# A streaming encoder layer on eight cores: the second group's input projection moved from the main list to the feed-forward's list

### Which function is being tuned?

```python
def reference(...):
    xp, xs = x_prompt, x_sample                     # (1, 16384, 1024) and (8, 16, 1024)
    # 1. mixer: band attention (8 heads x 64, chunks c-8..c) beside a gated depthwise convolution
    q, k, v, u = in_proj(rms_norm(xp, g_mix_pre[l]), w_in[l])     # w_in (1024, 2560): q k v ga gb
    a = band_attn_prompt(q, k, v, att_rel_bias[l])
    c = conv_branch(u_ext, w_dw[l], b_dw[l], conv_ln_g[l], conv_ln_b[l])   # u = ga * sigmoid(gb)
    xp = xp + rms_norm(merge_out(a, c, g_attn_out[l], g_conv_out[l], w_out[l]), g_mix_post[l])
    # 2. memory attention: 4 heads x 256 into 256 memory tokens
    mk, mv = mem_kv(mem_prompt, g_mem_kv[l], w_mem_k[l], w_mem_v[l])
    xp = xp + rms_norm(mem_attn(rms_norm(xp, g_mem_pre[l]), mk, mv, w_mem_q[l], w_mem_o[l]), g_mem_post[l])
    # 3. feed-forward 1024 -> 4096 -> 1024 with squared ReLU
    xp = xp + rms_norm(sq_relu_mlp(rms_norm(xp, g_ffn_pre[l]), w_ffn_up[l], w_ffn_down[l]), g_ffn_post[l])
    # the same for xs, with cached keys, values, conv rows and memory keys and values
```

### Which lines change?

One projection in another list, in other banks, with other turns.

The 26 steps of group 1's input projection leave the main list and stand in FILL behind the memory keys and values and ahead of group 0's feed-forward, with the gate's second half (`ga`) at the end. They take their PSUM from the three PB banks. ScalarE and VectorE get waits on the last readers of the buffers that these steps write, and the first wait of the convolution's eviction is on `ga` in place of `v`. The turns of all engines are new from there on.

```diff
+EARLY = 1
+def early_steps():
+    steps = in_proj([EARLY])
+    gate = [x for x in steps if x[0] in ("ush", "ga", "usp")]
+    return [x for x in steps if x not in gate] + gate

-        for n, x in enumerate(in_proj([g])):
+        for n, x in enumerate(in_proj([g]) if g > EARLY else []):
             steps += [x]

 def fill_steps():
-    steps = memory_kv()
+    steps = memory_kv() + early_steps()

 TURNS = {                                   # PE, where the lists part
-    ... (0, 8), (1, 10), (0, 3), (1, 5), (0, 126), (3, 2), (0, 13), ...
+    ... (1, 10), (0, 3), (1, 5), (0, 76), (3, 1), (0, 3), (3, 1), (0, 4), (3, 1), (0, 2), (3, 1),
+    (0, 2), (3, 1), (0, 3), (3, 1), (0, 9), (3, 1), (0, 2), (3, 2), (0, 5), (3, 2), (0, 3), (3, 4), (0, 2),
+    (3, 12), (0, 9), (3, 3), ...

+        projected = lambda g: PB if g == EARLY else PA
             # TensorE: q, k, v, gb, ga, as here for q
-                out = PA.take(pe, sig, ("q", g, oc), (("qo", g, oc), 0), among=3)
+                out = projected(g).take(pe, sig, ("q", g, oc), (("qo", g, oc), 0), among=3)
             # ScalarE: q, k, v, gb
+                if g == EARLY:
+                    act.wait_ge(*at("mS_ps", g - 1, 3, 1))          # q
+                    act.wait_ge(*at("S_ps", g - 1, 3, 1, 4))        # k
+                    act.wait_ge(*at("PV_ps", g - 1, 3, 1))          # v
+                    act.wait_ge(*at("mO_ps", g - 1, 3, 1))          # gb
             # VectorE, eviction of the convolution
-                dve.wait_ge(*at("v_ps", g, GROUPS[g].nt - 1))
+                dve.wait_ge(*at(*(("ga_ps", g, 3) if g == EARLY else ("v_ps", g, GROUPS[g].nt - 1))))
```

More of the change, by code:

```diff
@@ L320 @@
     "PE": [(0, 113), (1, 2), (0, 4), (1, 2), (0, 1), (3, 1), (0, 1), (3, 1), (0, 1), (1, 3), (0, 1), (3, 1), (0, 1),
[26 rows of a table removed]
-    "ACT": [(0, 119), (3, 1), (0, 3), (3, 3), (0, 3), (3, 1), (0, 6), (3, 1), (0, 1), (3, 1), (0, 2), (3, 1), (0, 8),
[20 rows of a table removed]
-    "DVE": [(0, 56), (1, 1), (0, 34), (1, 1), (0, 22), (1, 2), (0, 5), (1, 10), (0, 12), (1, 3), (0, 6), (1, 1),
[19 rows of a table removed]
[28 rows of a table added]
+    "ACT": [(0, 118), (3, 1), (0, 1), (3, 1), (0, 2), (3, 1), (0, 3), (3, 1), (0, 1), (3, 1), (0, 8), (3, 2), (0, 3),
[21 rows of a table added]
+    "DVE": [(0, 41), (1, 1), (0, 15), (1, 1), (0, 56), (1, 1), (0, 2), (1, 1), (0, 3), (1, 10), (0, 12), (1, 3),
[22 rows of a table added]
 }
@@ L459 @@
 STAGING = {s: n % 2 for n, s in enumerate(x for x in MAIN if x[0] in ("px", "xr"))}
+EARLY_STEPS = set(early_steps())
 class Signals:
@@ L484, in named @@
             return name + "_halo"
+        if (step, *key) in EARLY_STEPS:
+            return name + "_early"
         if name in PER_STAGING:
@@ L861, in k @@
                 pe.wait_ge(*at("xT", g, GROUPS[g].nt - 1, 0))
-                out = PA.take(pe, sig, ("k", g, oc), (("k", g, oc), 0), among=3)
+                out = projected(g).take(pe, sig, ("k", g, oc), (("k", g, oc), 0), among=3)
                 feature_major(w, xn0(g), GROUPS[g].n, oc, out).then_inc(*up("k_ps", g, oc))
@@ L871, in v @@
                 w = block(g, "v")
-                out = PA.take(pe, sig, ("v", g, ti), (("vt" if GROUPS[g].last else "v", g, ti), 0), among=3)
+                out = projected(g).take(pe, sig, ("v", g, ti), (("vt" if GROUPS[g].last else "v", g, ti), 0), among=3)
                 token_major(w, xn0(g), ti * 128, rows(g), out).then_inc(*up("v_ps", g, ti))
@@ L877, in gb @@
                 pe.wait_ge(*at("xT", g, GROUPS[g].nt - 1, 0))
-                out = PA.take(pe, sig, ("gb", g, oc), (("gb", g, oc), 0))
+                out = projected(g).take(pe, sig, ("gb", g, oc), (("gb", g, oc), 0))
                 feature_major(w, xn0(g), GROUPS[g].nc, oc, out, GROUPS[g].c0).then_inc(*up("gb_ps", g, oc))
@@ L882, in ga @@
                 w = block(g, "ga")
-                out = PA.take(pe, sig, ("ga", g, oc), (("u32" if GROUPS[g].last else "u", g, oc), 0))
+                out = projected(g).take(pe, sig, ("ga", g, oc), (("u32" if GROUPS[g].last else "u", g, oc), 0))
                 feature_major(w, xn0(g), GROUPS[g].nc, oc, out, GROUPS[g].c0).then_inc(*up("ga_ps", g, oc))
@@ L1122, in q @@
                 act.wait_ge(*at("q_ps", g, oc))
-                activation(out=qT(g)[:, 2 * oc, 0:n], in_=PA.of["q", g, oc][:, 0:n], func=AF.Identity,
+                if g == EARLY:
+                    act.wait_ge(*at("mS_ps", g - 1, 3, 1))
+                activation(out=qT(g)[:, 2 * oc, 0:n], in_=projected(g).of["q", g, oc][:, 0:n], func=AF.Identity,
                            scale=head[:, 0:1]).then_inc(*up("q", g, oc))
@@ L1127, in k @@
                 act.wait_ge(*at("k_ps", g, oc))
-                src = PA.of["k", g, oc]
+                if g == EARLY:
+                    act.wait_ge(*at("S_ps", g - 1, 3, 1, 4))
+                src = projected(g).of["k", g, oc]
                 if smp(g):
@@ L1144, in v @@
                 act.wait_ge(*at("v_ps", g, ti))
+                if g == EARLY:
+                    act.wait_ge(*at("PV_ps", g - 1, 3, 1))
                 to = VRs[0:16, 4, :, 0:64] if smp(g) else VR[:, (GROUPS[g].T0 + ti) % 8, :, 0:64]
@@ L1147, in v @@
                     act.wait_ge(*at("vrs"))
-                activation(out=to, in_=PA.of["v", g, ti][0:r, :].rearrange("p (h d) -> p h d", h=8),
+                activation(out=to, in_=projected(g).of["v", g, ti][0:r, :].rearrange("p (h d) -> p h d", h=8),
                            func=AF.Copy).then_inc(*up("v", g, ti))
@@ L1154, in gb @@
                 act.wait_ge(*at("gb_ps", g, oc))
-                activation(out=s, in_=PA.of["gb", g, oc][:, 0:n], func=AF.Exp, scale=-1.0).then_inc(*up("gb", g, oc, i=0))
+                if g == EARLY:
+                    act.wait_ge(*at("mO_ps", g - 1, 3, 1))
+                activation(out=s, in_=projected(g).of["gb", g, oc][:, 0:n], func=AF.Exp, scale=-1.0).then_inc(*up("gb", g, oc, i=0))
                 act.wait_ge(*at("gb", g, oc, i=0))
@@ L1387, in v1 @@
                 dve.wait_ge(*at("v_ps", g, ti))
+                if g == EARLY:
+                    dve.wait_ge(*at("PV_ps", g - 1, 3, 1))
                 dve.wait_ge(*at("d_more", i=2))
@@ L1399, in vt @@
                     dve.wait_ge(*stored("vt", g, ti))
-                copy(out=stage("vt", g, ti)[0:r, :], in_=PA.of["v", g, ti][0:r, :]).then_inc(*up("vt", g, ti))
+                copy(out=stage("vt", g, ti)[0:r, :], in_=projected(g).of["v", g, ti][0:r, :]).then_inc(*up("vt", g, ti))
             def ush(g):
@@ L1407, in ga @@
                 n = GROUPS[g].nc
-                src, s = PA.of["ga", g, oc][:, 0:n], gate(g)[:, oc, 0:n]
+                src, s = projected(g).of["ga", g, oc][:, 0:n], gate(g)[:, oc, 0:n]
                 dve.wait_ge(*at("ga_ps", g, oc))
@@ L1421, in q @@
                 dve.wait_ge(*at("q", g, oc))
-                ts(out=qT(g)[:, 2 * oc + 1, 0:n], in0=PA.of["q", g, oc][:, 0:n], scalar1=head[:, 1:2], scalar2=None,
+                ts(out=qT(g)[:, 2 * oc + 1, 0:n], in0=projected(g).of["q", g, oc][:, 0:n], scalar1=head[:, 1:2], scalar2=None,
                    op0=ALU.mult).then_inc(*up("qo", g, oc))
@@ L1426, in u32_ @@
                 n, tail = GROUPS[g].n, nq_tail(g)
-                tt(out=utail(g)[:, oc, :], in0=PA.of["ga", g, oc][:, n - tail:n],
+                tt(out=utail(g)[:, oc, :], in0=projected(g).of["ga", g, oc][:, n - tail:n],
                    in1=gate(g)[:, oc, n - tail:n], op=ALU.mult).then_inc(*up("u32", g, oc))
```

### What does the profiler show before the change?

How to read it: one execution, slowest core, us unless ns; L and a number is a source line. 1 busy time by engine, 2 the same in 40 slices (tenths; PEclk the granted TensorE clock), 3 DMA queues, 4 the chain that set the end, 5 groups by cost and what they waited for, 6 DMA issues and landing times.

```text
span 1313.2 us, 20595 instructions; the slowest of 8 cores (1290.8 to 1313.2 us)
## 1 busy us (share of the span) xinstructions
PE 1090.2 (83%) x6748; PEld 538.9 (41%) x6748; DVE 585.3 (45%) x835; ACT 770.9 (59%) x1608; POOL 105.6 (8%) x126
## 2 busy tenths in 40 slices
PE   4859866756987699989989799999787899977895
PEld 2335532333454344434454344444453344433342
DVE  1344865335257543314288542354486514241124
ACT  5564786576368668633378866754388755352333
POOL 2020000000000010100100011101000101110100
PEclk9959966888998799989999889999898999998898
DMA  9999641553993569599989869799984697999982
GB/s 189 181 137 129 115 81 48 74 103 83 165 189 56 85 87 158 98 161 162 157 145 193 137 101 174 134 162 203 222 203 62 106 159 128 154 201 209 141 131 97
DMA packets 153544, 181.22 MB, mean 138 GB/s; under 512 B 20610, under 2 KB 138288, under 8 KB 153408
## 3 DMA queue, kind: packets, MB, share of 16 engines
q0 software_dynamic: 122048, 119.73, 66.0%
q1 hardware_dynamic: 31392, 60.17, 15.7%
HBM read 276.21 MB, written 23.33 MB: 228 GB/s over the span
## 4 chain that ended last, share of the span: by engine, by line
PE 52%; ACT 17%; DMA 15%; issue 9%; DVE 6%; ACTq 1%; another core or an unknown queue 0%; POOL 0%; DVEq 0%; POOLq 0%; SPq 0%
PE p_PB L1033 13%; PE p_PB L787 12%; PE p_PA L787 10%; PE p_PA L793 9%; DMA s_ring<-wdn 6%; DMA s_ring<-wup 4%; DMA s_ring<-w_in 3%; PE p_PA L907 2%; ACT s_P L1181 2%; ACT s_junk L1085 2%; ACT s_junk L1266 2%; PE p_PA L946 1%; PE p_PT L850 1%; ACT s_tCB L1300 1%; ACT s_xnb L1092 1%
## 5 line engine op out<-in xcount | busy, mean ns | idle before, releaser
L787 PE MATMUL p_PB<-s_hnB,s_ring 128*128 128x512 bf16 (+1 forms) x1088 | 252.8, 387 | 14.1 <-DMA s_ring<-wup 12.0
L1033 PE MATMUL p_PB<-s_ring,s_hid 128*128 128x512 bf16 x1024 | 239.3, 390 | 14.6 <-DMA s_ring<-wdn 8.3
L787 PE MATMUL p_PA<-s_UV,s_ring 128*128 128x512 bf16 x768 | 174.9, 389 | 2.8 <-DVE s_UV L1376 1.5
L1599 DVE TENSOR_TENSOR s_acc<-s_acc,p_PB 128x512 f32<-128x512 f32 x96 | 65.2, 687 | 245.3 <-PE p_PB L1033 245.3
L787 PEld LDWEIGHTS p_PB<-s_hnB,s_ring 128*128 128x128 bf16 x1088 | 106.9, 101 | 139.9 <-issue 36.3
L1033 PEld LDWEIGHTS p_PB<-s_ring,s_hid 128*128 128x128 bf16 x1024 | 101.1, 100 | 140.9 <-issue 32.3
L1300 ACT ACTIVATE s_tCB<-p_PB 128x512 f32<-128x512 f32 (+1 forms) x160 | 81.7, 510 | 125.6 <-PE p_PB L787 122.4
L793 PE MATMUL p_PA<-s_ring,s_mixT 128*128 128x512 bf16 x512 | 120.5, 393 | 4.9 <-DVE s_xt L1580 3.0
L787 PEld LDWEIGHTS p_PA<-s_UV,s_ring 128*128 128x128 bf16 x768 | 76.1, 100 | 97.5 <-issue 12.8
L1474 DVE TENSOR_TENSOR s_slab<-s_same,s_wph 128x1152 bf16<-128x1152 bf16 x64 | 84.9, 1351 | 39.4 <-PE p_PA L946 39.2
L850 PE MATMUL p_PT<-s_idb,s_xnb 128*128 128x128 bf16 (+1 forms) x456 | 38.3, 232 | 63.0 <-ACT s_xnb L1092 34.8
(11 more groups left out here) (221 smaller groups left out, 1381.3 us busy)
## 6 DMA issues: line engine op xcount, KB each, us to landing
s_ring<-wup POOLq DMA_DIRECT2D x32, 1024.0 KB, 19.5
s_ring<-wdn POOLq DMA_DIRECT2D x32, 1024.0 KB, 18.3
s_ring<-w_in POOLq DMA_DIRECT2D x20, 1024.0 KB, 17.9
s_xt<-xh SPq DMA_DIRECT2D x16, 512.0 KB, 11.6
s_ring<-w_out POOLq DMA_DIRECT2D x8, 1024.0 KB, 13.3
s_ring<-wq POOLq DMA_DIRECT2D x8, 1024.0 KB, 11.4
s_ring<-wo POOLq DMA_DIRECT2D x8, 1024.0 KB, 14.0
y<-s_xt SPq DMA_DIRECT2D x16, 512.0 KB, 6.5
```

The lines of the kernel that those rows point to most:

```text
L787: m = mm(out[:, 0:n], lhsT=w[:, kc, oc * 128:(oc + 1) * 128], rhs=src[:, kc, c0:c0 + n], start=(kc == 0), stop=(kc == 7))
L1033: m = mm(out[0:r, :], lhsT=hidden(g)[:, (8 * c + kc) % 12, ti * 128:ti * 128 + r], rhs=w[:, kc, :], start=(kc == 0), stop=(kc == 7))
L1599: tt(out=a, in0=a, in1=PB.of["dn", g, c, half, ti][0:r, :], op=ALU.add).then_inc(*up("acc", g, c, half, ti))
```

### What were the times without the change?

| | |
|---|---|
| time, median of 3 runs | 1302.27 us (1298.1 to 1305.67) |
| profiled execution | 1314.28 us; span of its slowest core 1313.2 us |
| spans of the eight cores | 1290.8 to 1313.2 us |
| TensorE (PE) matmuls busy | 1090.2 us, 83% |
| ScalarE (ACT) busy | 770.9 us, 59% |
| VectorE (DVE) busy | 585.3 us, 45% |
| mean granted TensorE clock, slowest core | 0.917 |
| chain that ended last | PE 52%, ACT 17%, DMA 15%, issue 9%, DVE 6% |

### What happened to the run time?

The kernel now needs 0.62% less time.

| | before | changed |
|---|---|---|
| time, median, runs of the two side by side | 1304.59 us | 1295.74 us |
| ratio to before, with its 95% interval | 1 | 0.9938 (0.9920 to 0.9955) |
| profiled execution; span of its slowest core | 1314.28; 1313.2 us | 1293.58; 1292.5 us |
| PE, ACT, DVE busy | 1090.2, 770.9, 585.3 us | 1079.2, 771.1, 583.2 us |
| mean granted TensorE clock, slowest core | 0.917 | 0.934 |

The medians are of all runs; the ratios leave out runs in which one die was slower, at a lower granted clock. By the ratio the change is worth 0.62%, 8.1 us of 1304.59.

The account below looks back on a forecast made before the run. From 290 to 330 us the chain of memory attention and residual norms was taken as the bound; 13.6 us idle plus 3.1 and 1.1 us of clock gave at most 17.8, two thirds counted, 12 us: 1290 us, range 1275 to 1307.

Parts of the forecast that it names:

- Where it can begin: Group 1's input projection can begin only when that group's last rows are normed and transposed, at about 291 us.
- What it can win: From 290 to 330 us, TensorE's idle 13.6 us plus perhaps 3.1 and 1.1 us by the clock: 17.8 us at most.
- the idle 13.6 us: TensorE's idle time in the four 10 us windows from 290 to 330 us, which the moved projection could fill.
- 4.2 us for the clock: Possible gain from TensorE's granted clock, 0.54 in the first window and 0.65 in the last: 3.1 and 1.1 us.
- ScalarE as the limit: ScalarE, idle 15.9 of 40 us, gets twelve gate passes and twelve evictions, up to 16.9 us, partly lengthening the residual chain.
- The wait for weights: The chain follows the first feed-forward weight block (wup) for 28.66 us; slots come free sooner, so it lands sooner.
- That the 12 us would last: The 12 us won beside the first group's memory attention were expected to last, since all later groups follow in order.
- counter-case: Gate passes add 16.9 us to ScalarE's chain, convolution starts late, later turns fit worse: 1313 us; chance of slower 0.17.
- The term for the overlap: Gain from running the projection beside the first group's memory attention: two thirds of 17.8 us, 12 us.

### Why was the prediction right, and where its sum was off?

**The main cause.** The kernel became 0.62% faster (ratio 0.9938, 0.9920 to 0.9955; again 0.9944 on another chip) because the 160 matmuls of the second group's input projection now begin in the time that TensorE spent waiting in the first group's memory attention. TensorE was busy for 26.37 us of the 40 from 290 to 330 us before, and is for 39.72 now. With the projection put back behind that memory attention, and all else of the change left in, the kernel took 0.9998 (0.9970 to 1.0026) of the time before, and the first score of the second group's attention came 241.6 us after that of the first group, for 224.3 us in the changed kernel. Other banks and another list win nothing without the overlap.

**Where it can begin: right.** The prediction let the projection start at about 291 us, when the last rows are normed and transposed. The first gate pass comes at 292.8 us (median of the cores), 331.5 before.

**What it can win: 17.8 us at most, right as a bound for the overlap.** It was the idle 13.6 us and 4.2 us for the clock. With the same turns (the order in which the engines take the steps of their lists) in the attention, the overlap makes the second group's attention start 17.3 us sooner (224.3 us for 241.6 with the projection put back). The granted clock, which had been at 0.65 from 320 to 330 us, where TensorE was busy for 3.15 us, stays at 1.00 where it is busy throughout; over the 40 us it is 0.98 for 0.80 (medians of the cores). The prediction counted no loss of clock behind the projection, and there it is 0.83 for 1.00 from 350 to 380 us, beside a TensorE that waits.

**ScalarE as the limit: this step failed.** The prediction took a third off because twelve gate passes and twelve evictions would lengthen the residual chain. They do: the last residual norm of that memory attention comes at 330.0 us for 322.4 (medians). But no cost of it shows (17.3 us of 17.8 are won), since the projection's matmuls run on to 348 us without a gap on the slowest core and the first score follows them; the norms end some 18 us ahead. A lengthened chain is a loss only where it still ends last.

**The wait for weights: misread, without effect on the sum.** The prediction named 28.66 us in which the chain followed the first feed-forward block. That row says that the block was the last thing to arrive, not that TensorE stood still: before, it waited 1.1 us for it on the slowest core (1.4 on one other; on six no wait for it shows) and computed the projection meanwhile. The view of waits tells the two apart.

**That the 12 us would last: this failed too, in a way that the prediction had only in its counter-case.** The counter-case had the convolution start late because its input comes last; the sum put nothing down for it. The second group's attention takes 65.6 us from first to last score for 55.2. Its convolution needs the gate's product, copied across partitions by 16 transfers. Before, the gate was formed ahead of q, k and v, and most of the 24.6 us from the last product to the first matmul on the copies passed beside these projections: TensorE waited 1.5 us for them on the median core, 4.3 at most. In the changed kernel the gate stands last, the product is ready no sooner (345.7 us for 345.3), and the first matmul on the copies comes 24.7 us behind it, at 369.9 us for 370.2. So the convolution starts no sooner, though the scores do. TensorE waits 5.8 us for the copies on the median core and 9.2 on the slowest, which is busy for 7.47, 6.47 and 3.61 us of ten in three windows running. With the copies fed from a buffer that was ready, and the order kept, which leaves out the second group's own convolution input, the same stretch took 58.6 us for 68.0 beside it on the same chip, and the kernel 6.2 us less (1300.27 for 1306.44). The other 3.4 us (58.6 less 55.2) are there with the projection behind the memory attention and no wait for copies, too: they go with the rest of the change, its turns, lists and banks, and not with the overlap. The Trainium skill, "DMA: Bandwidth & Descriptors", "Rules for kernel authors", says to issue a DMA early, compute, and wait on its semaphore late; the two kernels agree, with 1.5 us of waiting on the median core in the one that has the projections to compute meanwhile, and 5.8 in the other.

The new turns, with the lists and banks that no run parts from them, win 8.4 us between that attention and the end of the second group's memory attention (174.1 us for 182.5, and 174.1 and 174.2 in two kernels with the projection put back behind the first group's memory attention, the gate last in one and early in the other), and in the later groups it goes again: from there to the end these two take 692.2 and 694.0 us for 685.3. They come out at 0.9998 and 1.0002 of the time before, so that over the whole program the new turns without the overlap are worth nothing that shows. With new turns kept only from the first group's memory attention to the end of the second's, the time was 0.9911 (0.9887 to 0.9935) of before.

**The sum.** 12 us were forecast, 8.1 measured. The term for the overlap was too small (12 for 17.3 us), and a term of some 7 to 9 us was missing: the wait for the copies of an input that had been put last (65.6 and 68.0 us of scores in the two profiles, less 58.6 without the wait). The two errors go against each other, and 17.3 less 7 to 9 us is 8 to 10. The mechanism of the win was right; that the sum came as near as it did was partly luck. Moving the gate forward again is not free: with the gate early beside the memory attention, its product staged in the accumulators, the scores took 58.7 us, but TensorE was busy only 13.12 of 20 us from 330 to 350 us, waiting for evictions of q, and the time was 0.9947 (0.9921 to 0.9972). Whether an order without that stall gives the 7 us was not tried.

### What carries over to other kernels?

Independent work put into another stage's idle time can win about that idle time, even when it delays the stage, as long as it ends last itself: here 17.3 us of a bound of 17.8, with the stage's last norm 7.6 us later. When such work is reordered to fit, look for what its results fed: a copy whose flight was hidden behind the rest of the work comes into the open when its producer goes to the end. And read a row of the chain that names a transfer together with the view of waits, before counting it as lost time.

### What did the runs show of the hardware?

Copies of 32 KB are slow for their size here. In the transfers of the kernel before they take 7.5 us from issue to landing (medians of the slowest core), and a weight block of 1024 KB takes 19.5:

```profile
s_ring<-wup POOLq DMA_DIRECT2D x32, 1024.0 KB, 19.5
...
s_U<-s_mixT SPq DMA_DIRECT2D x64, 32.0 KB, 7.5
```

The issues go one after another; the timeline of the changed kernel's SyncE queue, 345 to 362 us, has 16 of them in 11.67 us:

```profile
349.86 11.67 SPq L1726 DMA_DIRECT2D s_U<-s_mixT  x16
```

With the last issue at 360.25 us and the landing at 376.14 us, beside weight loads (DMA shares of 1.04 to 1.25), 512 KB within the core are 26 us away from the product on that core, and 23.2 to 26.6 us on the eight. It is no fixed price. With the projection behind the memory attention and the gate last, the same 16 copies took as long to issue (11.1 to 12.0 us) and landed 14.9 us after the product on the median core, 13.9 to 24.9 over the eight. What sets the difference is open: there the core with 24.9 us had a DMA share of 1.06 meanwhile, one with 15.4 us a share of 1.16 (worked out from the trace between product and landing).

The Trainium skill, "DMA: Bandwidth & Descriptors", "Rules for kernel authors", says to coalesce many small transfers, since under 64 KB one pays mostly overhead. The 7.5 us for 32 KB beside 19.5 us for 32 times as much are in keeping with that, but no run here parts overhead from waiting behind the weights, and none makes fewer, larger copies of these.
